# Transposed tokens first, row sums in the gaps: a reordered hybrid attention block on eight cores

## The diff under test

Five things are done, in one step.

1. SyncE loads the first part of the constants (`pack`, 161 KB) behind the eight token tiles, not ahead of them; VectorE's wait for it moves behind the root.
2. TensorE does 18 products of 128 x 128 on token tiles 1 to 6 as they land, into a bank (`WARM_BANK`) that nobody reads, before the column sums. Two `ada1` tiles instead of one stand before each of the first two turns.
3. Unit 0 is split before the first `copy_row` and `modulate`. The hi and lo of channel tile 0 are made in two parts, latents first, and the first three token tiles wait only for theirs (`h_lat_done`).
4. Rows of `ada_r`: fewer sums among K's products and before the heads (20 rows before soften(0), not 24), two per pair of heads, and 26 instead of 24 before the MLP. GpSimd loads 20 rows before the pool windows, four more after them, and the rest behind bias 7 without waiting for the merge. All rows are summed after the first group of `hidden(1)`, and the four `ada_r` slots join the weights' ring at unit `U_M` + 32, not + 44.
5. In the heads both `split_to` run one or more units further ahead, ahead of the exponents and maxima.

The diff, shortened:

```diff
@@ -62,7 +62,7 @@
 RAW_RING, HI_RING = 11, 5
-JOIN_H, JOIN_ADA = U_GP, U_M + 44
+JOIN_H, JOIN_ADA = U_GP, U_M + 32
 H_SLOTS, ADA_SLOTS = (11, 12, 13), (14, 15, 16, 17)
@@ -75,8 +75,8 @@
 ADA_R = 4 * KD
-R_SUMMED = (0, 0, 1, 3, 5, 7, 8, 9)
-R_BEFORE_BIAS, R_BEFORE_MLP = 16, 24
+R_SUMMED = (0, 0, 1, 2, 4, 5, 6, 7)
+R_BEFORE_BIAS, R_BEFORE_HEADS, R_BEFORE_MLP = 16, 20, 26
@@ -384,9 +386,9 @@
         sp.dma_start(c_col[:], a["c_col"]).then_inc(d_c, 16)
-        sp.dma_start(pack[:, 0:PACK_FIRST], a["pack"][:, 0:PACK_FIRST]).then_inc(d_pack, 16)
         for n in range(KD):
             sp.dma_start(xT[:, n, :], a["xT"][n]).then_inc(d_x[n], 16)
+        sp.dma_start(pack[:, 0:PACK_FIRST], a["pack"][:, 0:PACK_FIRST]).then_inc(d_pack, 16)
         load_t(2)
@@ -468,16 +470,16 @@
             load_bias(h)
-        load_r(R_BEFORE_MLP)
+        load_r(R_BEFORE_HEADS)
         pool.wait_ge(d_late, 16)
...
                 load_bias(5)
+        load_r(R_BEFORE_HEADS + ADA_RING)
         load_bias(6)
         load_bias(7)
-        pool.wait_ge(merged_done, 2)
         load_r(ADA_R)
@@ -511,7 +513,9 @@
                     for t, b in zip(tiles, banks):
-                        if h_wait and t == 0:
+                        if h_wait and k == 0 and t == 0:
+                            pe.wait_ge(h_lat_done, 1)
+                        elif h_wait and t == (BLOCKS if k == 0 else 0):
                             pe.wait_ge(h_done, k + 1)
@@ -553,6 +557,10 @@
+        for k in range(1, KD - 1):
+            pe.wait_ge(d_x[k], 16)
+            for n in range(3):
+                mm(bank[WARM_BANK][:, 0:P], xT[:, k, 0:P], xT[:, k, 0:P], start=True, stop=True)
         pe.wait_ge(silu_done, 1)
@@ -565,11 +573,10 @@
         last.then_inc(rb_ps, 1)
-        ada1((2,))
         turn_ada1(0)
-        ada1((3, 4))
+        ada1((2, 3))
         turn_ada1(1)
-        ada1((5,))
+        ada1((4, 5))
@@ -766,7 +773,7 @@
-        pe.wait_ge(ada_r_used, R_BEFORE_MLP)
+        pe.wait_ge(ada_r_used, GATE2 * KD)
         pe.wait_ge(g_ready, 2)
@@ -863,6 +870,7 @@
         fn(rt[:, 0:NT], ms[:, 0:NT], ACT.Sqrt).then_inc(root_done, 1)
+        split_to(U_K + 1)
         copy_row(0)
@@ -876,9 +884,7 @@
                 copy_row(k + 1)
-            if k == 0:
-                split_to(U_K + 1)
-            elif k == KD - 2:
+            if k == KD - 2:
                 split_to(U_Q + 1)
@@ -934,7 +940,7 @@
                bank[b][:, c0 * ROWS:c1 * ROWS].rearrange("p (s r c) -> p s r c", r=ROWS, c=QUARTER), ACT.Copy).then_inc(u_copied, 1)
-        split_to(U_GP + 4)
+        split_to(U_GP + 7)
@@ -966,12 +972,12 @@
                         .then_inc(y_hi_done, 1)
-            split_to(U_GP + 4 * p + 8)
+            split_to(U_GP + 4 * p + 8 + (p < PAIRS - 1))
             turned_out(2 * p + 1)
...
                 exponents(2 * p + 3)
-                split_to(U_GP + 4 * p + 10)
+                split_to(U_GP + 4 * p + 11)
         fn(gate[0][:, :], gate[0][:, :], ACT.Sigmoid).then_inc(gate_done, 1)
@@ -1085,7 +1091,6 @@
-        dve.wait_ge(d_pack, 16)
         for k in range(1, KD):
@@ -1097,33 +1102,42 @@
         newton(rs[:, 0:NT], ms[:, 0:NT], rt[:, 0:NT])
+        dve.wait_ge(d_pack, 16)
         for t in range(NT):
...
+        split_to(U_K + 1)
+        modulate(0)
         dve.wait_ge(rb_copied, 1)
         normalise(0)
-        modulate(0)
         for k in range(KD):
-            if k + 1 < KD:
+            if 1 <= k < KD - 1:
                 normalise(k + 1)
...
                 split_to(U_K + k // 2 + 1)
+            if k == 0:
+                x = slice(0, LAT)
+                dve.wait_ge(h_full, 1)
+                V.tensor_copy(hi_h[:, k, x], xT[:, k, x]).then_inc(h_lat_hi, 1)
+                dve.wait_ge(h_lat_hi, 1)
+                TT(lo_h[:, k, x], xT[:, k, x], hi_h[:, k, x].bitcast(F32), ALU.subtract).then_inc(h_lat_done, 1)
+            x = slice(LAT if k == 0 else 0, T)
             dve.wait_ge(h_full, 2 * k + 2)
-            V.tensor_copy(hi_h[:, k, :], xT[:, k, :]).then_inc(h_hi_done, 1)
+            V.tensor_copy(hi_h[:, k, x], xT[:, k, x]).then_inc(h_hi_done, 1)
             dve.wait_ge(h_hi_done, k + 1)
-            TT(lo_h[:, k, :], xT[:, k, :], hi_h[:, k, :].bitcast(F32), ALU.subtract).then_inc(h_done, 1)
+            TT(lo_h[:, k, x], xT[:, k, x], hi_h[:, k, x].bitcast(F32), ALU.subtract).then_inc(h_done, 1)
+            if k == 0:
+                normalise(1)
             if k < KD - 1:
                 modulate(k + 1)
-            if k == 0:
-                split_to(U_K + 1)
-            elif k >= KD - 2:
+            if k >= KD - 2:
                 split_to(U_Q + k - (KD - 2) + 1)
...
         split_to(U_Q + 3)
-        sum_to(10)
+        sum_to(8)
         split_to(U_V)
@@ -1165,7 +1179,7 @@
         split_to(U_V + 4)
-        sum_to(11)
+        sum_to(10)
         dve.wait_ge(d_late, 16)
@@ -1200,10 +1214,10 @@
+        split_to(U_P + 2)
         sum_to(14)
-        split_to(U_P + 2)
+        split_to(U_GP)
         sum_to(16)
-        split_to(U_GP)
@@ -1232,15 +1246,16 @@
-        for n in range(4):
-            split_to(U_GP + n)
-            sum_to(18 + 2 * n)
+        split_to(U_GP + 2)
+        sum_to(18)
         split_to(U_GP + 4)
+        sum_to(R_BEFORE_HEADS)
+        split_to(U_GP + 5)
         soften(0)
         soften(1)
-        split_to(U_GP + 5)
         for p in range(PAIRS):
-            split_to(U_GP + 4 * p + 6 - (p == PAIRS - 1))
+            if p < PAIRS - 1:
+                split_to(U_GP + 4 * p + 7)
             if p == PAIRS - 1:
@@ -1248,11 +1263,14 @@
             if p + 1 < PAIRS:
+                sum_to(R_BEFORE_HEADS + 2 * p + 1)
                 soften(2 * p + 2)
                 soften(2 * p + 3)
-            split_to(U_GP + 4 * p + 7)
+            split_to(U_GP + 4 * p + 8)
             take_values(p)
-            split_to(U_GP + 4 * p + 8)
+            split_to(U_GP + 4 * p + 9)
+            if p + 1 < PAIRS:
+                sum_to(R_BEFORE_HEADS + 2 * p + 2)
@@ -1338,8 +1356,8 @@
             split_to(turn_place(g) + 6)
-            if g < 2:
-                sum_to(R_BEFORE_MLP + 4 * g + 4)
+            if g == 0:
+                sum_to(R_BEFORE_MLP + 4)
             for half in range(2):
...
                 dve.wait_ge(at_hi_done, 2 * g + half + 1)
```

More of the change, by code:

```diff
@@ L312, in build_in @@
     xr_done, h_full, h_hi_done, h_done = sem("xr_done"), sem("h_full"), sem("h_hi_done"), sem("h_done")
+    h_lat_hi, h_lat_done = sem("h_lat_hi"), sem("h_lat_done")
     zsq_done, zsum_done, z_scaled, va_ps = sem("zsq_done"), sem("zsum_done"), sem("z_scaled"), sem("va_ps")
@@ L348, in build_in @@
     SSQ_BANK = 2
+    WARM_BANK = 3
     ADA_BANKS = (5, 6, 7)
```

2 lines of the change are left out of this document (1 added, 1 removed).

## The program it belongs to

```python
mod = silu(c) @ ada_w + ada_b            # sh1, s1, g1, sh2, s2, g2 of 1024 each
h  = rmsnorm(x, norm1_g) * (1 + s1) + sh1         # context tokens: the same with c_ctx
u_pool, q, k, v, gate_pool, gate_na = split(h @ w_in)      # widths 512 x 4, 1024 x 2
k, q = rmsnorm(heads(k)), rmsnorm(heads(q)); q_rot, k_rot = axial_rope(q), axial_rope(k)
na   = softmax([q_rot.k_rot in an 8 x 16 window + bias, q.k_ctx] / 8) @ [v, v_ctx]   # 8 heads
pool = (centred mean over 2/4/8/16 positions - u_pool) @ pool_w * pool_scale
merged = sigmoid(gate_pool) * (pool @ w_branch_pool) + sigmoid(gate_na) * (na @ w_branch_na)
x = x + g1 * (merged @ w_out)
h2 = rmsnorm(x, norm2_g) * (1 + s2) + sh2
x = x + g2 * ((relu(h2 @ mlp_w1) ** 2) @ mlp_w2)           # hidden width 4096
```

## Where the time went without the edit

| | |
|---|---|
| median of 2 runs | 343.14 us (342.71 to 343.57) |
| the profiled execution | 341.39 us |
| its span on the slowest core (4) | 339.5 us |
| spans of the 8 cores | 330.7 to 339.5 us |
| busy on core 4: TensorE, VectorE, ScalarE, GpSimd | 87%, 76%, 54%, 12% |
| moved by DMA on core 4 | 90.37 MB, 266 GB/s over the span |

### Profiler output for the unedited kernel

One profiled execution on the slowest core, in us unless ns is written; L12 is line 12 of the kernel. 1 busy time (PEld: TensorE's weight loads), 2 busy tenths in 40 slices (PEclk: granted clock), 3 DMA queues, 4 the chain that ended last, 5 costly groups with the idle time before them and its releaser, 6 DMA issues.

```text
span 339.5 us, 4184 instructions; the slowest of 8 cores (330.7 to 339.5 us)
## 1 busy us (share of the span) xinstructions
...
## 2 busy tenths in 40 slices
...
GB/s 173 310 350 323 330 320 312 332 334 314 342 143 124 248 275 281 304 330 96 266 175 167 157 240 234 290 297 249 268 329 329 333 339 325 318 325 341 322 42 62
DMA packets 25592, 90.37 MB, mean 266 GB/s; under 512 B 3042, under 2 KB 3170, under 8 KB 25572
## 3 DMA queue, kind: packets, MB, share of 16 engines
...
HBM read 89.58 MB, written 0.52 MB: 265 GB/s over the span
## 4 chain that ended last, share of the span: by engine, by line
PE 51%; DVE 25%; DMA 12%; ACT 5%; issue 5%; SPq 1%; ACTq 0%; DVEq 0%
DVE w_lo L1037 14%; PE ps L492 13%; PE ps L494 12%; PE ps L493 12%; DMA raw<-in_units 6%; PE ps L543 5%; DVE acc L1057 4%; DMA ada_r<-in_ada_r 3%; DMA xT<-in_xT 3%; ACT w_hi L845 2%; PE ps L673 1%; PE ps L682 1%; PE ps L551 1%; PE ps L662 1%; DVE xsum L1093 1%
## 5 line engine op out<-in xcount | busy, mean ns | idle before, releaser
L1037 DVE TENSOR_TENSOR w_lo<-raw,w_hi 128x1024 fp32r<-128x1024 f32 x112 | 131.6, 1224 | 13.2 <-ACT w_hi L845 13.1
L845 ACT ACTIVATE w_hi<-raw 128x1024 fp32r<-128x1024 f32 x112 | 115.0, 1058 | 29.7 <-DMA raw<-in_units 19.8
L1057 DVE SCALAR_TENSOR_TENSOR acc<-ada_r,c_silu,acc 128x1024 f32<-128x1024 f32 x30 | 38.6, 1287 | 5.9 <-DMA ada_r<-in_ada_r 4.9
L456 POOL DMA_DIRECT2D ada_r<-in_ada_r x32 | 17.2, 539 | 196.4 <-DVE acc L1057 111.1
L492 PE MATMUL ps<-w_hi,hi_h 128*128 128x512 f32 x88 | 38.9, 442 | 1.0 <-issue 1.0
L494 PE MATMUL ps<-w_lo,hi_h 128*128 128x512 f32 x88 | 37.9, 430 | 0.0
L493 PE MATMUL ps<-w_hi,lo_h 128*128 128x512 f32 x88 | 37.9, 430 | 0.0
L492 PE MATMUL ps<-w_hi,aT_hi 128*128 128x512 f32 x64 | 26.4, 413 | 6.1 <-DVE aT_lo L1346 2.9
L492 PE MATMUL ps<-w_hi,h_hi 128*128 128x512 f32 x64 | 26.1, 407 | 1.0 <-issue 1.0
L494 PE MATMUL ps<-w_lo,aT_hi 128*128 128x512 f32 x64 | 25.7, 401 | 0.0
L493 PE MATMUL ps<-w_hi,h_lo 128*128 128x512 f32 x64 | 25.6, 401 | 0.0
(11 more groups left out here) (186 smaller groups left out, 517.5 us busy)
## 6 DMA issues: line engine op xcount, KB each, us to landing
raw<-in_units SPq DMA_DIRECT2D x112, 512.0 KB, 12.0
ada_r<-in_ada_r POOLq DMA_DIRECT2D x32, 512.0 KB, 9.6
raw<-in_ada_t SPq DMA_DIRECT2D x8, 512.0 KB, 11.8
ada_t<-in_ada_t SPq DMA_DIRECT2D x8, 512.0 KB, 17.0
...
xn<-in_x SPq DMA_DIRECT2D x1, 512.0 KB, 5.7
```

The source lines that it names most:

```text
L456: pool.dma_start(ada_r[next_r % ADA_RING][:], a["ada_r"][next_r]).then_inc(d_r[next_r % ADA_RING], 16)
L845: fn(w_hi[hi_slot(split)][:], raw[s][:], ACT.Copy).then_inc(hi_done, 1)
L1037: TT(w_lo[s][:], raw[s][:], w_hi[hi_slot(split)][:].bitcast(F32), ALU.subtract).then_inc(lo_done, 1)
L1057: ins = STT(out=acc[:, m, :], in0=src, scalar=c_silu[:, k, 0:1], in1=acc[:, m, :], op0=ALU.mult, op1=ALU.add)
```

## Expected

The slowest core, core 4, was taken to set the end, with VectorE and the weight stream nearly full in the MLP. -2.7 and -5.3 make -8.0 us, from the runs' median 343.14 to 335.1; range 327.5 to 340.5.

## On the chip

Change in run time: -4.0%.

The changed kernel takes **329.16 us** in the median of 11 runs, the one before beside it 342.30 (10 runs): 0.960 of its time, with a 95% interval of 0.955 to 0.966 (executions in which cores of one die were held at a lower clock are left out of the ratio). The profiled execution takes 328.1 us. Forecast were 335.1 us and 327.5 to 340.5. On a second chip the changed kernel had a median of 344.45 us and the one before 340.86.

The account below looks back on a forecast made before the run.

Parts of the forecast that it names:

- the sum of -8.0 on core 4: Whole kernel on the slowest core: -2.7 us up to the MLP's start, -5.3 in the MLP, span 331.5.
- rival 1: Whole kernel: the clock is even, no slowest core at 0.81 through K; 330 us; chance 0.23.
- core 0's kind: Cores at the higher clock through K and the pool input: 9 us earlier at unit 23, about 14 in all.
- rival 2: Whole kernel: denser work brings more stretches at 0.81, the MLP keeps its 93.8 us; 340 us; chance 0.19.
- Start, -2.5: Start of the kernel: first product at 28.1 us instead of 30.66 on core 4; bounds 0 and -3.5.
- K's stage keeps the shift: K up to the pool input: TensorE sets the pace, so the start's 2.5 us stay; last product at 131.4.
- Soften(0): Before the heads: fewer row sums let it start at 138.9 us instead of 145.41 on core 4, 127 on core 0.
- Row 20: Heads: asked for late, landing 4.4 us, VectorE waits before soften(2); unit 23 at 161.5 instead of 163.41, -1.9 so far.
- The estimate from the shared port: Pool windows 0 and 1: VectorE's port use lengthens them by up to 2 us and moves row 20 as much.
- the total of -6: Whole kernel on core 4: the total instead of -8 if port contention delays the windows and row 20.
- Rest of the heads, -0.8: Unit 23 to the MLP: early splits give -1.8 us, the lower clock after the gap costs +1.
- MLP, -5.3 (2.6 to 8.2): MLP: two row sums and two transfers fewer; 3.4 us of transfer and 1.9 of VectorE's lag.

Follow-up runs that it names:

- after_again: The changed kernel, unaltered, on another chip: 344.45 us in the median of 8 runs, the kernel before beside it 340.86.
- old_start: The changed kernel with items 1 to 3 taken back, so with the start of the kernel before: 334.77 us (6 runs).
- join44: The changed kernel with only the join of the four ada_r slots back at unit U_M + 44: 346.36 us (4 runs).
- row20_early: The changed kernel with rows 20 and 21 asked for before the pool windows, 22 and 23 after the second window: 329.36 us in the median of 8 runs.
- old_mlp_rows: The changed kernel with the MLP's row sums and join as before (24 rows summed ahead of it, 8 in it): 345.1 us (6 runs).
- no_warm: The changed kernel without the 18 products on landing token tiles: 333.9 us (7 runs).
- start_only: The kernel before with items 1 to 3 alone: 343.58 us (12 runs), the kernel before beside it 340.86, ratio 1.0025.
- row20_nowarm: The changed kernel with rows 20 to 23 asked for earlier and without the 18 products: 317.31 us (6 runs), ratio 0.933 to the kernel before.

## Review

### Why the prediction was right or wrong

The forecast was 335.1, the range held 329.16, and the sum of -8.0 on core 4 is near what the change brings at equal clock: 331.1 to 322.3 and 336.7 to 329.6, -8.8 and -7.1; where both stretches are at 0.81 it is -1.0 (343.4 to 342.4). The 13 us of the first runs are such gains and the clock: in the later series most cores of before are near 0.90 (273 of 416 spans), in its first trace cores 4 and 5 are, and in the first runs of the changed kernel nearly none was. That is rival 1 with its 330, and the number is in part luck: rival 1 had core 0's kind gain 13, and at the full clock the gain is 8.8. On the second chip rival 2 came true, and beyond its 340: the MLP at 0.81 doesn't keep its length of 119.6 us but takes 123.6.

The sum was made for a core at 0.81 from K to the heads and at 1.00 in the MLP. The profiled execution of the changed kernel has none, but that of after_again has two, cores 0 and 1:

```profile
core 0: 330.1 us, clock 0.879
core 1: 335.7 us, clock 0.878
...
138.70 0.41 DVE L1230 TENSOR_REDUCE cmax<-ps 128x1 f32<-128x256 f32 x1
...
155.78 1.28 DVE L1063 SCALAR_TENSOR_TENSOR acc<-ada_r,c_silu,acc 128x1024 f32<-128x1024 f32 x1 [12.17 <-DMA ada_r<-in_ada_r]
...
159.20 1.21 DVE L1043 TENSOR_TENSOR w_lo<-raw,w_hi 128x1024 fp32r<-128x1024 f32 x1
```

The last three rows are core 0's: soften(0) at 138.70 (138.9 forecast), row 20 summed from 155.78 (156.7), unit 23 at 159.20 (161.5), the end at 330.1 (331.5). Core 1 has 139.25, 160.12, 163.54 and 335.7; there the landing took 8.5 us, on core 0 4.7. The MLP takes 114.2 and 115.0 us, where 114.2 was forecast. So on the kind of core that it was made for the sum came out step by step, and what decided over the time was how many cores are of that kind. On cores at the full clock the heads gained more than that sum's terms and the MLP less. The error lay in giving one slow core's sum for the time, with the even clock and the lower one as rivals at chances of 0.23 and 0.19; the clock decided more than any term.

*Start, -2.5.* Right in size at the first product (30.5 to 28.0 in the mean). "K's stage keeps the shift" failed in part: 1.2 are left at soften(0) in the mean (old_start). Three cores keep nearly all of it; on the other five TensorE waits for an `ada_t` tile near 46 us, 0.5 to 1.8 us, and on cores 0 and 2 the clock drops behind that wait (0.91 from 40 to 60 us). DMA is at its full share there; why the tile lands later on some cores was not tried. At equal clock the end still shows 2.2. Of the pieces: column sums 1.25 us where 1.5 were forecast; the two `ada1` tiles 3.54 and not 2.1 on core 4.

*Soften(0).* Core 0's kind was to have it at 127, core 4 at 139. The mean is 128.4, with all eight cores at the full clock in K; the twelve cores at 0.81 there, in the traces of after_again and join44, have it at 138.7 to 141.0. Right by the count for both kinds.

*Row 20.* The mechanism was right: asked for behind window 3, waited for by VectorE for more than 10 us (16.04), TensorE idle beside it at a low clock (0.82). The landing was mis-sized: 4.4 taken, 8.5 measured on core 4 (140.16 to 148.61) and 6.5 to 8.9 on all eight, near the median of 8.8 and not the least; only on cores at 0.81 was it as short as 4.3 (4.3 to 9.1, join44 and after_again). The argument "nothing else is moved then" failed: DMA ran at 0.95 of its capacity between 127.6 and 148.6, probably since TensorE, with units split ahead, had freed slots for the weight stream; that is argued, not tried. At unit 23 9 us were forecast for core 0's kind; measured were 6.7 in the mean, 2.8 on core 0. What I had not seen at all is how early unit 23 could be: the prediction has no time for it without the wait, and the expectation of row20_early still held soften(2) 13 us behind soften(0), as before. With units split ahead it is 6 to 9. So the wait cost 14 us at unit 23 and 11 at the end, more than the whole change brought.

The estimate from the shared port, up to 2 us on windows 0 and 1, is right in size for them on some cores: they took 9.3 us on all eight, where before took 8.8 on core 4 and 7.7 and 7.5 on cores 0 and 1. But row 20 didn't move by it, for windows 2 and 3, which VectorE's wait leaves alone, took 8.4 us in place of 9.5 to 9.7. So the total of -6 did not come from there.

*Rest of the heads, -0.8.* From unit 23 to the MLP it is -1.0 on core 0 (157.0 to 212.3 before, 154.1 to 208.4 after): 0.8 forecast. The early splits were priced at 1.8 us over the heads; in row20_early they are worth 3.6 to 4.9. In the changed kernel the wait for row 20 may have hidden part of it; their worth there was not measured.

*MLP, -5.3 (2.6 to 8.2).* 3.8 in the traces (119.6 to 115.8 in the mean), of which old_mlp_rows undoes about 3 in the MLP and 2.3 in the span at the full clock. The least, VectorE's 2.6, was the better guess; the 3.4 for transfers did not add to it. At 0.81 in the MLP the term is nil. That the join gives nothing was right.

*Rival 2.* "Denser work brings more stretches at 0.81" is half shown. What goes with them in K is, as far as the counts go, the 18 products: on one chip 2 of 192 cores without them (old_start, no_warm and before) and 34 of 112 with them; on another start_only 41 of 96 against 12 of 136. The heads' denser work alone doesn't bring them (row20_nowarm, 2 of 48). Before has 41 of 424 core spans under 0.89 without any products, so they are not needed for it. These are counts of cores in few executions, in which neighbours fall together, so they show that the two go together and not by what path; why products that end before 16 us matter from 35 on was not tried. Whether the MLP's stretch has to do with the kernel at all stays open: it came and went between series. The Trainium skill (page "TensorE: Matmul & The Clock Gate", Part 1) has the 13/16 hold the whole die; the runs agree in the figure, and differ in the extent, and here the runs decide: in after_again cores 0 and 1 have a mean clock of 0.88 and 2 and 3 of the same die 0.96 (0.81 and 1.00 between 40 and 120 us).
